# A decoder layer on eight cores: all eight panels of the output projection multiplied as plain float32

### Which function is being tuned?

```python
x = x + 0.5 * swiglu(rms_norm(x, ffn1_norm), w_gate, w_up, w_down)
h = rms_norm(x, mix_norm); proj = h @ w_in
y_ssm = mamba2_branch(z, xbc, dt_raw, ...)          # chunked scan
y_att = dsa_branch(q, k, v, q_idx, k_idx, w_idx)    # top-k attention
merged = sigmoid(g_ssm) * (y_ssm @ w_branch_ssm) + sigmoid(g_att) * (y_att @ w_branch_attn)
x = x + merged @ w_out
x = x + 0.5 * swiglu(rms_norm(x, ffn2_norm), w_gate2, w_up2, w_down2)
out = rms_norm(x, final_norm)
```

### Which lines change?

Six names are added to the set of panels that are not split, so that it holds all eight panels of the output projection. The six are no longer converted by ScalarE nor subtracted by VectorE, take no buffer of `wH` and `wL`, and TensorE multiplies them from `raw`. The order of steps stays.

```diff
 WHOLE = {PANEL[s] for s in steps_of("""
-down2.0.0 down2.10.1 down2.5.1 down2.6.1 down2.7.1 down2.9.0 out.0.1 out.3.1 own.ga1.2 own.ga1.3 own.gs1.2
-own.q1.2 own.z0.2 own.z0.3 own.z1.0 own.z1.3 ssm.0.0 ssm.0.1 ssm.1.0 ssm.6.0 ssm.7.1 up2.0.1 up2.1.0 up2.3.0
-up2.7.0
+down2.0.0 down2.10.1 down2.5.1 down2.6.1 down2.7.1 down2.9.0 out.0.0 out.0.1 out.1.0 out.1.1 out.2.0 out.2.1
+out.3.0 out.3.1 own.ga1.2 own.ga1.3 own.gs1.2 own.q1.2 own.z0.2 own.z0.3 own.z1.0 own.z1.3 ssm.0.0 ssm.0.1
+ssm.1.0 ssm.6.0 ssm.7.1 up2.0.1 up2.1.0 up2.3.0 up2.7.0
 """)}
```

### What did one profiled run look like?

The page is one execution under the profiler, slowest core; times in us unless marked ns, Lnnn a source line. Parts: engine busy times, 40 slices in busy tenths (PEclk is TensorE's granted clock), DMA queues, the critical chain, the costliest instruction groups (busy, mean ns, idle before and its releaser), DMA issues.

```text
span 795.4 us, 9605 instructions; the slowest of 8 cores (791.3 to 795.4 us)
## 1 busy us (share of the span) xinstructions
PE 782.5 (98%) x3588; PEld 614.4 (77%) x3588; DVE 482.8 (61%) x629; ACT 397.9 (50%) x529; POOL 119.1 (15%) x135
## 2 busy tenths in 40 slices
PE   7999999999999999999999999999999999999997
PEld 5788888888888888888887777787788786667875
DVE  4654334333433333333498898998877787778984
ACT  5533222323232132232445655678687677579974
POOL 3132221222122100000250021020031014000000
PEclk8999999999999999999999999999999999999999
DMA  7433233222322323222353356644524589999992
GB/s 221 129 106 133 80 106 105 80 87 99 106 77 95 101 73 106 90 96 88 132 197 119 109 185 203 218 136 136 181 94 168 210 282 313 344 320 346 315 345 83
DMA packets 36238, 127.54 MB, mean 160 GB/s; under 512 B 4240, under 2 KB 4560, under 8 KB 36192
## 3 DMA queue, kind: packets, MB, share of 16 engines
q1 hardware_dynamic: 35856, 126.80, 47.7%
q0 software_dynamic: 192, 0.11, 0.3%
q10 hardware_dynamic: 144, 0.02, 0.0%
HBM read 126.64 MB, written 0.26 MB: 160 GB/s over the span
## 4 chain that ended last, share of the span: by engine, by line
PE 88%; DVE 5%; DMA 4%; ACT 1%; issue 1%; SPq 0%; DVEq 0%; ACTq 0%
PE bank L1406 21%; PE bank L1407 21%; PE bank L1408 21%; PE bank L1452 4%; DMA raw<-w 4%; PE bank L1449 4%; PE bank L1453 4%; DVE wL L1020 4%; PE bank L1551 2%; PE bank L1593 1%; PE bank L1625 1%; PE bank L1613 1%; PE bank L1618 1%; PE bank L1575 1%; PE bank L1570 1%
## 5 line engine op out<-in xcount | busy, mean ns | idle before, releaser
L1020 DVE TENSOR_TENSOR wL<-raw,wH 128x1024 fp32r<-128x1024 f32 (+2 forms) x212 | 262.1, 1261 | 186.9 <-ACT wH L752 185.9
L752 ACT ACTIVATE wH<-raw 128x1024 fp32r<-128x1024 f32 (+2 forms) x213 | 215.3, 1038 | 74.9 <-PE bank L1408 61.5
L1406 PE MATMUL bank<-aH,wH 128*128 128x512 f32 (+1 forms) x552 | 218.1, 395 | 0.2 <-DVE wL L1020 0.2
L1407 PE MATMUL bank<-aL,wH 128*128 128x512 f32 (+1 forms) x552 | 214.8, 389 | 0.0
L1408 PE MATMUL bank<-aH,wL 128*128 128x512 f32 (+1 forms) x552 | 214.8, 389 | 0.0
L1406 PEld LDWEIGHTS bank<-aH,wH 128*128 128x128 f32 x552 | 104.1, 189 | 26.7 <-issue 3.6
L1407 PEld LDWEIGHTS bank<-aL,wH 128*128 128x128 f32 x552 | 104.1, 189 | 24.6 <-issue 1.4
L1408 PEld LDWEIGHTS bank<-aH,wL 128*128 128x128 f32 x552 | 104.1, 189 | 23.8
L1407 PE MATMUL bank<-hL,wH 128*128 128x512 f32 x176 | 69.8, 396 | 0.0
L1406 PE MATMUL bank<-hH,wH 128*128 128x512 f32 x176 | 69.8, 396 | 0.0
L1408 PE MATMUL bank<-hH,wL 128*128 128x512 f32 x176 | 69.8, 396 | 0.0
(11 more groups left out here) (278 smaller groups left out, 955.6 us busy)
## 6 DMA issues: line engine op xcount, KB each, us to landing
raw<-w SPq DMA_DIRECT2D x219, 512.0 KB, 5.4
raw<-w SPq DMA_DIRECT2D x16, 448.0 KB, 3.1
xT<-xT_in SPq DMA_DIRECT2D x3, 512.0 KB, 10.0
raw<-w SPq DMA_DIRECT2D x4, 256.0 KB, 9.4
raw<-w SPq DMA_DIRECT2D x2, 444.0 KB, 3.0
xT<-xT_in SPq DMA_DIRECT2D x2, 256.0 KB, 5.7
raw<-w SPq DMA_DIRECT2D x1, 296.0 KB, 2.6
outT<-xsk SPq DMA_DIRECT2D x2, 128.0 KB, 1.8
```

What stands on the lines that cost most here:

```text
L752: A(wH[SPLIT_OF[p]][:, 0:WIDTH[p]], raw[SLOT_OF[p]][:, 0:WIDTH[p]], ACT.Copy).then_inc(hi_done, 1)
L1020: V.tensor_tensor(wL[SPLIT_OF[p]][:, 0:WIDTH[p]], raw[SLOT_OF[p]][:, 0:WIDTH[p]], wH[SPLIT_OF[p]][:, 0:WIDTH[p]].bitcast(F32), ALU.subtrac ...
L1406: mm(out, h, rh(b), start=first and b == 0, stop=False)
L1407: mm(out, h, rl_(b), start=False, stop=False)
```

### What were the times without the change?

| | |
|---|---|
| time, median of 3 runs (lowest to highest) | 804.75 us (803.01 to 806.57) |
| the profiled execution: time, span | 797.14 us, 795.4 us |
| TensorE (PE) busy | 782.5 us, 98% |
| VectorE (DVE) busy | 482.8 us, 61% |
| ScalarE (ACT) busy | 397.9 us, 50% |
| share of TensorE in the chain that ended last | 88% |
| high half of a panel, ScalarE (L752) | 1038 ns, 213 times |
| low half of a panel, VectorE (L1020) | 1261 ns, 212 times |
| output projection's matmuls on `mS` | 691 to 702 us of the span |

### Did it help?

Run time went up by 0.51%.

The change makes the kernel slower by half a per cent: the median of 16 runs is 808.45 us after and 803.72 us before. Some executions of any kernel here run longer on one die at a lower granted clock; every ratio in this text leaves those out. The ratio of after to before is 1.0051, 95% interval 1.0039 to 1.0062, that is 4.1 us of 803.72.

A forecast was written before the change was run, and what follows sets the result against it. The prediction took TensorE to bound the kernel where the change acts. It summed 4.7 - 0.3 - 0.4 = 4.0 us, took 4.2 with later refills, and gave 808.9 us as likeliest, range 806.2 to 811.8 us.

The forecast's parts named there:

- TensorE's own time: Output projection: a whole panel costs 1.72 us against 0.94 split, 0.78 us more each, 4.7 us for six.
- Gaps of TensorE before a split panel: Output projection: relieving ScalarE and VectorE closes small TensorE gaps before split panels, saving some 0.3 us in all.
- The late panel at the end of the second feed-forward block: Short stall behind the last panel load's landing: TensorE comes later, the DMA does not, so 0.38 us should go.
- Later refills: Panel buffers, held until their multiplication ends, refill later: a little added, taking the sum from 4.0 to 4.2 us.
- The way named for the other side: Following stage: ScalarE's and VectorE's relief hides half the added TensorE time, end near 806.5 us; within 0.5% had chance 0.44.

### Why the prediction held, and which of its terms were off

The main cause of the 4.1 us is TensorE's own time: six panels of the output projection that took 24 float32r matmuls of 512 columns, 0.23 us each in the chain, take 24 float32 passes of 0.43 us. With the six panels not split in either case and only those matmuls changed, the projection takes 16.0 us with float32 passes and 11.4 us with float32r, 4.6 us or 0.77 us a panel. The prediction put 0.78 us a panel and 4.7 us in all, from the chain's distances. Read from the trace's durations, 592 and 394 ns a record, the panel would have come out 0.79 us dearer too, since the pipeline adds about the same 0.16 us to both.

The page on FP8 and Floating Point Precision of the Trainium skill (TensorE Precision Notes) says that true float32 makes four passes through the array. The trace comes close to that in cost: a float32 matmul of 512 columns shows two records of 0.43 us, 0.86 us, 3.7 times the 0.23 us of a float32r matmul. Since a split panel already takes two of the quick ones for each block, being whole costs 1.72 us instead of 0.93, not four times as much.

The small gains were forecast in kind, and one was mis-sized.
- Gaps of TensorE before a split panel: 0.3 us forecast, 0.4 measured. The projection took 11.8 us before and 11.4 with the relief alone, that is, with the six panels not split but multiplied in as many float32r matmuls as before. The gaps were two starts of TensorE, 0.47 and 0.43 us instead of 0.23, that fall just behind the end of VectorE's subtractions.
- The late panel at the end of the second feed-forward block: it was forecast to be hidden, worth the 0.38 us of one stall on one core. That 0.38 us is a piece of the chain on ScalarE; TensorE's own wait, for an eviction (`tm`) that stood on ScalarE behind the late panel's conversion, is this row of the same trace, and nearly as long:

```profile
778.17 1.08 PE L1551 MATMUL bank<-fold,tm 128*128 128x64 f32 x8 [0.39 <-ACT tm L806]
```

The wait was hidden, as forecast. The bulk of the loads came no later (the DMA engines' share fell below half 88 us after the projection's first matmul before and after, on a mean of the cores), while TensorE came 4.2 us later. But the wait's worth differs from core to core: in another profile of the kernel before, the down-projection stretch took 65.1 or 65.2 us on four cores and 65.4 to 66.0 us on the others, and after the change 65.1 or 65.2 us on all eight. As the metric is the slowest core, the wait counts with what it is there, up to 0.9 us. With three panels changed instead of six the projection already grew by 2.0 us, the mean span of the cores by 1.8 and the kernel by only 1.1 us, and all but one core were rid of the wait.

- Later refills: 0.2 us was added because a whole panel's buffer is held until it has been multiplied. No run shows such a cost: the DMA engines stayed at a share of 1.0 through the projection, and at a clock of 1.00 the down-projection stretch after the change took 65.1 to 65.2 us, no longer than on the cores without the wait before the change. With the buffers held and TensorE not later it took 65.1 us on six cores, 65.3 and 66.2 us on the others, much as before the change.

With the measured terms the sum is 4.6 - 0.4 and less up to 0.9 for the late panel, 3.3 to 4.2 us. The measured ratio of 1.0051 is 4.1 us, with an interval of 3.1 to 5.0 us, so the forecast of 4.2 us lies closer to the result than its terms by themselves would warrant: the late panel was put too low and a cost that no run shows was added, and that part of the agreement is luck. In a second comparison of the two kernels the span grew by 4.2 us on a mean over the eight cores and by 3.9 us on the slowest.

The way named for the other side, that the relief of ScalarE and VectorE hides half of the added time, did not come about: the relief alone makes the kernel 0.1% faster (ratio 0.999, 0.9979 to 1.000), and with the splits kept beside the float32 passes it was no slower than with them left out. In the stretch behind the projection TensorE was full already, busy for all 20 us from 720 to 740 us before the change. That does not mean that VectorE was off the way to the end: on the slowest core before the change the chain runs through it in the second feed-forward block, and from there through the load that it released to the late panel.

```profile
726.13 9.19 DVE wL L1020 x8
...
756.27 1.11 DVE wL L1020
```

All that this way cost TensorE was the late panel's wait, and relieving VectorE in the projection did not remove it: with the relief alone one core still took 66.2 us.

What stays open: with the six panels multiplied as float32 but still split the ratio was 1.0036 (1.0026 to 1.0046) and for the change itself 1.0051 (1.0037 to 1.0066), on different chips. The intervals overlap; whether the difference is real was not settled. Nothing in the two traces accounts for it: the projection takes 16 us and the down-projection stretch 65.1 to 65.2 us in both.

### What carries over to other kernels?

Price a swap of split multiplication for plain float32 by the distance between matmul starts on TensorE, and weigh it against what the split costs on the engine that ends last there; a split engine that is busy for 70% of a stage but seldom waited for has little to give, here 0.4 us against 4.6. Where transfers are saturated behind the stage, look for the panel that comes late at the end on the slowest core: TensorE time added ahead of it is partly free there while that wait lasts, here some 0.9 us of the first 2.0. Half the dose makes such a gain easier to see than the whole. That the time added beyond it costs its full price is likely, but the two doses with their intervals do not show it.

### What did the runs show of the hardware that was not expected?

In the first profile after the change the granted clock fell on all cores in the second feed-forward block, though TensorE was busy for all 20 us from 720 to 740 us on every core. The stretches of one core (the last three numbers are the granted clock, the DMA share and GB/s):

```profile
720.00:730.00 10.00, 10.00 (x46) 7.16 (x46) 7.80 (x12) 8.88 (x15) 0.00 (x0) 1.00 0.99 348
730.00:740.00 10.00, 10.00 (x42) 7.92 (x41) 10.00 (x10) 10.00 (x13) 0.00 (x0) 0.90 0.99 342
740.00:750.00 10.00, 10.00 (x52) 8.86 (x51) 9.30 (x12) 7.91 (x12) 0.00 (x0) 0.81 1.00 319
750.00:760.00 10.00, 10.00 (x46) 7.63 (x45) 9.68 (x11) 9.57 (x15) 0.00 (x0) 1.00 0.99 320
```

A float32r matmul then costs 0.26 us in the chain instead of 0.23, some 13% more while the clock is 19% lower in the 0.81 stretch, and the down-projection stretch took 66.4 to 67.7 us instead of 65.1. In a second profile of the same kernel the clock stayed at 1.00 there and the ratio to the kernel before was the same, 1.0051, so the fall is not needed for the result. The granted 0.81 is neither of the levels 1.2 and 2.4 GHz, but lies between them. The Trainium skill's page TensorE: Matmul & The Clock Gate (Part 1) describes a peak-current limiter that takes a die to 13/16 of 2.4 GHz and holds it while the load lasts. The 0.81 agrees with it; the holding does not, as this core was at 1.00 before and again from 750 us on under the same work, and that measurement decides here.

At the very end TensorE has idle stretches, and the granted clock of the last 10 us was 0.57 to 0.87 on every core of every profile. The last sixteen small matmuls (L1486) took 1.98 us on one core, at a granted clock of 1.00, and 3.26 us on the core of the same number in the other profile of the kernel after the change. There the clock fell while they ran and was 0.50, the lower level of 1.2 GHz, from 795 us on. These are 1.3 us that come and go with the execution.
